# Decoder layer on one core: the samples go through the out-projection ahead of tile 7, and the first expert's gate and up matrices are loaded and split around the end of attention

## The chip, the cores and the metric

The kernel runs on one core of a Trainium2 chip. The metric is the device time of one execution in microseconds (us), lower is better; the number for a kernel is the median of its runs.

## What is computed

One inference step of a one-layer decoder with parallel head groups, for 1024 prompt tokens and 8 samples of one token each, model width 1024:

```python
def hybrid_layer(x, p, lam, lam_init, s0, past_k, past_v):
    ...
    h = rmsnorm(x, norm1)
    gq, gk, gv, gr, log_a, dq, dk, dv = project_heads(h, w_in, w_a2, b_a)
    gla_o, s_new = gla_chunked(gq, gk, gv, log_a, s0)
    gla_o = rmsnorm(gla_o, gla_g) * jax.nn.silu(gr).reshape(B, L, GLA_HEADS, GLA_DV)
    ...
    mix = jnp.concatenate([gla_o.reshape(B, L, GLA_V), diff_o.reshape(B, L, DIFF_V)], axis=-1)
    x = x + mix @ w_out
    x = x + hier_moe(rmsnorm(x, norm2), w_rg, b_rg, w_re, b_re, w_gate, w_up, w_down)
    return x, dk, dv, s_new
```

The line left out computes `diff_o`: causal attention with two softmax maps per head, for the samples over 1024 cached positions. `hier_moe` picks for each token one of 4 groups and in it 2 of 4 experts (16 experts of width 256 in all), and adds the gated outputs of the two. A last RMSNorm gives `y_prompt` and `y_sample`; new keys and values and the GLA states are outputs too.

## The kernel before

The 1024 prompt tokens are 8 tiles of 128 rows (t = 0 to 7); the 8 samples are tile 8, of 8 rows (`NT` is 8, `rows(t)` gives the rows). Every matrix product is made from two fp16 halves of each fp32 operand: a high part (a ScalarE copy), a low part (what is left, by VectorE), and three matmuls (`split_mm`, lines 2329 to 2331). Each engine has one program, written out by hand; waits on semaphores tie them together, so the order of the lines in an engine's program is the order of its work. All loads and stores named here but one are issued by SyncE (SP), in program order.

The stages are: input projection and GLA; attention; out-projection, norm and router; the routing of tokens to experts; the experts; the final norm. Attention runs over units u = 0 to 31 (`UN` is 32), four heads to a query tile, and each engine's loop goes on to u = `UN` + 9 or + 10 with the work that trails behind the units.

**Early tiles.** For tiles 0 to 5 (`EARLY` is 6) the out-projection, the residual (`add_early`), the norm, the split of h2, its transposes and the router product lie inside this loop. The product is `early_product`; h2 is split into `h2se`, which is the first 2048 columns of `w_reg`; TensorE transposes its high and its low part in turn (`early_transpose`, L2658) into one bank (bank 4), which ScalarE must empty after each (`read_transposed`, L1306); then comes `early_router`. Tile 5 is the last of these: its two transposes are at u = `UN` + 7 and + 8.

**Late tiles.** Tile 6 is multiplied at u = `UN` + 4 (`product`, both halves), tile 7 and the samples after the loop. For each, in turn: `add_x` (L2000) adds x; `x1_square` on ScalarE (L1289); the mean on VectorE (L1861); the root on GpSimd (L940); the scaled h2 (L2007); its high part on ScalarE (L1387) and low part on VectorE (L2016); 16 transposes (L2749), read by two ScalarE instructions (L1394, L1396); 24 router matmuls; `logits` (L1895). The samples' product is made in parts in four column groups (`product_parts`, L2346 and L2350), copied out half by half, by ScalarE (L1400) and by VectorE (L2033), and summed by `product_sum` (L2612, L2614). Routing starts (L2064) when the logits of all nine tiles are there.

**The first expert's weights.** `load_gate_up(0)` (L781) puts w_gate and w_up, 1 MB each, into the first 4096 columns of `w_reg`. These columns hold `h2se` and, before that, the staging of w_out, so SP waits first for the last write of `h2se` to DRAM (`s_h2o`). `split_gate_up(0, j)` makes the high part on ScalarE (L1368) and the low part on VectorE (L1987); both ScalarE splits wait for both matrices. The ScalarE program after the loop:

```python
            for t in range(EARLY, NT + 2):
                if t == NT - 1:
                    act.wait_ge(s_mT, MIXED + NT + 1)
...
                if t <= NT:
                    r = rows(t)
                    x1_square(t, x1[0:r, t])
...
                if t < EARLY + 2:
                    split_gate_up(0, t - EARLY)
```

The second expert's matrices and the first one's w_down are loaded when SP has issued the last write of h2 and of x1; their splits (L1373, L1464, L1465) and GpSimd's low parts (L961) come before the first expert's matmuls. GpSimd gathers the first expert's tokens when routing has given the list (L968); TensorE transposes them (L2793), ScalarE reads the transposes (L1414).

Of the kernel before, what the change touches and what calls it, by code (L numbers as in the profile page):

```python
# [15 lines left out]
ALU = mybir.AluOpType  # L16
# [7 lines left out]
NB = 8  # L24
# [72 lines left out]
DEC_AT = 21  # L97
KCH = 4 * NB
# [63 lines left out]
def build(nc, I, O):  # L162
    ctx = ExitStack()
    with ctx:
# [355 lines left out]
        REQ = [(kind, t) for _, kind, t in sorted(MEAN_AT)] + [("x", t) for t in range(EARLY, NT + 1)] \  # L520
# [68 lines left out]
        def hidden_before(e):  # L589

            return e - 1 if one_bank(e) and one_bank(e - 1) else e

# [75 lines left out]
        def _(sp):  # L668
# [138 lines left out]
            for t in range(EARLY, EARLY + 2):  # L807
                sp.dma_start(xr[:, t % 2], x_p[t]).then_inc(s_xr[t % 2], 16)
            for i in range(2):
                sp.wait_ge(s_h2o[i], 16 * (EARLY // 2))  # L810
            sp.wait_ge(s_h2T, 2 * EARLY)
            load_gate_up(0)
            for t in range(EARLY, NT + 1):
                if t + 2 <= NT:
                    sp.wait_ge(s_x1, 2 * (t + 1))
                    sp.dma_start(xr[0:rows(t + 2), t % 2], x_p[t + 2] if t + 2 < NT else x_s).then_inc(s_xr[t % 2], 16)
                if t >= 0:
                    sp.wait_ge(s_h2h, t + 1)
                    sp.wait_ge(s_h2l, t + 1)
                    sp.dma_start(h2d[1 + t * P:1 + t * P + rows(t)], h2s[0:rows(t), t % 2]).then_inc(s_h2o[t % 2], 16)  # L820
                    sp.dma_start(sumd[t * P:t * P + rows(t)], x1[0:rows(t), t]).then_inc(s_x1o, 16)
# [203 lines left out]
        def _(act):  # L1025
# [259 lines left out]
            def x1_square(t, x):  # L1285
                r = rows(t)
                act.wait_ge(s_x1, 2 * (t + 1))
# [20 lines left out]
            for u in range(UN + 10):  # L1308
# [46 lines left out]
                if u == DEC_AT:  # L1355
# [7 lines left out]
                    act.wait_ge(s_deca, 2 + H)  # L1363

# [10 lines left out]
            for t in range(EARLY, NT + 2):  # L1375
                if t == NT - 1:
                    act.wait_ge(s_mT, MIXED + NT + 1)
                    act.activation(mixh[:, 4:8, SEQ:T], ps[:, 7, 0:4 * NB].rearrange("p (k b) -> p k b", k=4),
                                   ACT.Copy).then_inc(s_mh, 1)
                if t <= NT:  # L1380
# [7 lines left out]
                if t > EARLY:  # L1388
# [3 lines left out]
                    if v >= EARLY + 2:  # L1392
                        act.wait_ge(s_rt, v - 1)
# [1547 lines left out]
```

## Time and profile before

| | |
|---|---|
| runs | 917.7 us median of 3 (916.82 to 920.81) |
| the profiled execution's own time | 914.89 us |
| its span, first to last instruction | 913.1 us |
| mean granted TensorE clock | 0.943 |
| TensorE matmul busy | 788.1 us, 86% |
| VectorE busy | 561.8 us, 62% |
| ScalarE busy | 444.9 us, 49% |
| GpSimd busy | 249.2 us, 27% |
| DMA | 154.70 MB, mean 169 GB/s |

The profile is of one execution; its times are from the start of the span. Busy shares are means over stages: the stretch that the change touches, from 577 to 634 us, is one in which TensorE, ScalarE, VectorE and the DMA queue wait for each other in turn.

### The profile page before, as it was taken

What the parts mean: (1) busy time and instruction counts of PE and PEld (TensorE: products, weight loads), DVE (VectorE), ACT (ScalarE), POOL (GpSimd) and SP (SyncE); (2) the same over time, 40 slices, a digit from 0 to 9 for tenths busy, and PEclk for the clock granted to TensorE, in tenths of its full rate; (3) what the DMA queues carried; (4) which work ended last, traced back from release to release, by engine and by line L of the source; (5) the groups of instructions that cost most, each with busy time, mean ns of one, the idle gap of its engine ahead of it and who ended that gap; (6) DMA issues with size and microseconds to landing.
All of it is one profiled execution on the core that took longest, in us unless ns stands there. A gap on an engine that the chain in (4) does not pass through costs nothing. (4 is left out here: it accounts for less than half of the span.)

```text
span 913.1 us, 16430 instructions
## 1 busy us (share of the span) xinstructions
PE 788.1 (86%) x6255; PEld 494.6 (54%) x6255; DVE 561.8 (62%) x921; ACT 444.9 (49%) x855; POOL 249.2 (27%) x170
## 2 busy tenths in 40 slices
PE   3999979959899989976999998882389999998785
PEld 2766634335546644423566665441277787676551
DVE  6643569775444632248688875245675677787748
ACT  5432012557662412236467675234435757777733
POOL 2112987721134000002001000000424453532204
PEclk8999989979999999997999999986579999999998
DMA  9415795501031368881011101153596989999864
GB/s 310 102 50 151 234 300 183 194 0 47 1 99 47 93 224 256 258 279 69 25 70 70 71 24 47 47 209 129 190 312 222 293 259 302 304 338 342 233 207 186
DMA packets 98691, 154.70 MB, mean 169 GB/s; under 512 B 13573, under 2 KB 63301, under 8 KB 98610
## 3 DMA queue, kind: packets, MB, share of 16 engines
q1 hardware_dynamic: 91266, 132.97, 43.8%
q0 software_dynamic: 5728, 16.94, 7.3%
q10 hardware_dynamic: 1616, 3.70, 1.1%
q8 instruction: 51, 0.84, 0.4%
q14 instruction: 30, 0.25, 0.1%
HBM read 128.97 MB, written 27.48 MB: 171 GB/s over the span
## 5 line engine op out<-in xcount | busy, mean ns | idle before, releaser
L912 POOL TENSOR_TENSOR kv<-kv,gt 128x1024 f32<-128x1024 f32 x32 | 80.6, 2540 | 50.3 <-DMA kv<-in_cache_k 50.2
L2329 PE MATMUL ps<-hT_reg,w_reg 128*128 128x344 f16 x288 | 90.1, 313 | 3.5 <-DVE hT_reg L1564 3.5
L2330 PE MATMUL ps<-hT_reg,w_reg 128*128 128x344 f16 x288 | 89.9, 312 | 0.0
L2331 PE MATMUL ps<-hT_reg,w_reg 128*128 128x344 f16 x288 | 89.9, 312 | 0.0
L940 POOL TENSOR_TENSOR rst<-rst,neghalf 128x1 f32<-128x1 f32 (+3 forms) x27 | 24.8, 918 | 225.9 <-DVE rst L1861 225.9
L980 POOL DMA_INDIRECT sum_scratch<-kv,dest x23 | 59.4, 2583 | 89.9 <-DMA sum_scratch<-kv,dest 78.3
L2329 PE MATMUL ps<-w_reg,hT_reg 128*128 128x512 f16 x192 | 73.1, 381 | 1.9 <-ACT kv L1161 1.9
L2330 PE MATMUL ps<-w_reg,hT_reg 128*128 128x512 f16 x192 | 73.0, 380 | 0.0
L2331 PE MATMUL ps<-w_reg,hT_reg 128*128 128x512 f16 x192 | 72.9, 380 | 0.0
L1880 DVE TENSOR_REDUCE mxs<-ps 128x1 f32<-128x640 f32 (+7 forms) x48 | 45.7, 952 | 29.9 <-PE ps L2688 29.8
L2329 PE MATMUL ps<-hT_reg,dg_reg 128*128 128x128 f16 (+5 forms) x256 | 54.1, 238 | 2.0 <-DVE hT_reg L2157 2.0
L1320 ACT ACTIVATE hT_reg<-ps,mxn 128x128 f32<-128x128 f32 (+7 forms) x64 | 47.2, 740 | 17.7 <-DVE mxn L1881 11.5
L2329 PE MATMUL ps<-hT_reg,mix_reg 128*128 128x128 f16 (+4 forms) x256 | 52.9, 236 | 3.0 <-DVE hT_reg L2157 3.0
L1605 DVE TENSOR_REDUCE gbc<-kv 128x16 f32<-128x1024 f32 x32 | 38.8, 1215 | 26.2 <-POOL kv L912 26.2
L2330 PE MATMUL ps<-hT_reg,dg_reg 128*128 128x128 f16 (+5 forms) x256 | 54.1, 237 | 0.0
L2330 PE MATMUL ps<-hT_reg,mix_reg 128*128 128x128 f16 (+4 forms) x256 | 52.9, 236 | 0.0
L2331 PE MATMUL ps<-hT_reg,mix_reg 128*128 128x128 f16 (+4 forms) x256 | 52.8, 235 | 0.0
L2329 PE MATMUL ps<-w_reg,mix_reg 128*128 128x512 f16 x128 | 51.0, 399 | 0.0
L2331 PE MATMUL ps<-w_reg,mix_reg 128*128 128x512 f16 x128 | 50.7, 396 | 0.0
L2330 PE MATMUL ps<-w_reg,mix_reg 128*128 128x512 f16 x128 | 50.6, 396 | 0.0
L1298 ACT ACTIVATE hT_reg<-ps 128x512 f32<-128x512 f32 (+3 forms) x48 | 23.5, 489 | 45.0 <-PE ps L2633 44.1
L1579 DVE TENSOR_SCALAR dg_reg<-ps 128x512 f32<-128x512 f32 (+2 forms) x16 | 9.9, 616 | 54.7 <-PE ps L2331 45.0
(429 smaller groups left out, 2085.6 us busy)
## 6 DMA issues: line engine op xcount, KB each, us to landing
kv<-in_cache_k SPq DMA_DIRECT2D x64, 256.0 KB, 3.4
w_reg<-in_w_gate SPq DMA_DIRECT2D x16, 1024.0 KB
w_reg<-in_w_up SPq DMA_DIRECT2D x16, 1024.0 KB
w_reg<-in_w_down SPq DMA_DIRECT2D x16, 1024.0 KB, 14.8
w_reg<-in_w_in SPq DMA_DIRECT2D x12, 1024.0 KB, 6.6
mix_reg<-in_cache_v SPq DMA_DIRECT2D x32, 256.0 KB, 3.0
kv<-in_cache_v SPq DMA_DIRECT2D x32, 256.0 KB, 3.0
mix_reg<-in_x_prompt SPq DMA_DIRECT2D x8, 512.0 KB, 8.5
```

The costliest lines, as they stand in the source:

```text
L912: pool.tensor_tensor(pg, pg, qbc[:, b % 2].unsqueeze(1).to_broadcast([P, 2, 512]), ALU.mult).then_inc(s_kq, 1)
L940: pool.tensor_tensor(rst[pr, cr], rst[pr, cr], neghalf[pr, cr], ALU.pow).then_inc(s_rs, 1)
L980: pool.indirect_dma_start(out=sumd[:, :], out_offset=bass.IndirectOffsetOnAxis(ap=dest[0:r, 2 * e + g:2 * e + g + 1], axis=0), in_=yb[0:r, ...
L1298: act.activation(wT[:, v % 2, 4 * f:4 * f + w], ps[:, 4, 0:P * w].rearrange("p (j q) -> p j q", j=w), ACT.Copy).then_inc(s_wTe, 1)
L1320: act.activation(prob[:, u % 3, m, 0:n], scores(u, m), ACT.Exp, scale=DK ** -0.5 * ISC2, bias=mxn[:, u % 2, m:m + 1], accum_out=rsum[:, i ...
L1579: dve.tensor_scalar(*plain_target(g, blk, j), plain_scale(g, blk), None, ALU.mult).then_inc(s_ev[BANK[u]], 1)
L1605: dve.tensor_reduce(dsc[:, b, 2 * s:2 * s + 2], kv4[:, s].rearrange("p (g m d) -> p g m d", g=2, m=8), AX, ALU.add).then_inc(s_kh, 1)
L1880: link(dve.tensor_reduce(mxs[:, u % 2, ms], sc, AX, ALU.max))
L2329: pe.matmul(out, lh, rh, start=start, stop=False)
L2330: pe.matmul(out, lh, rl, start=False, stop=False)
L2331: return pe.matmul(out, ll, rh, start=False, stop=stop)
```

## The change

Five things change, all between the end of attention and the start of routing.

1. A table, `LATE = (0, ..., 6, 8, 7)`, sets the order of the tiles from position 6 on: tile 6, the samples, tile 7. The semaphore counts go by position p.
2. w_gate of expert 0 is loaded into columns 2048 to 4096 of `w_reg` as soon as w_out is split, ahead of the early tiles' writes; ScalarE splits it at u = `UN` + 3, VectorE at `UN` + 4. w_up goes into the same columns when that is done and the h2 write of tile 5 and the x loads for tile 6 and the samples are issued; ScalarE splits it at `UN` + 6, VectorE at `UN` + 7. SP no longer waits for the `h2se` write to land ahead of it.
3. The samples' transposes of `dod`, `product_parts` and `product_sum` move into the loop (`UN` + 6, + 8, + 9), into banks 6, 2 and 3; so do `add_x` of tile 6 and the two copies of the parts.
4. `product` of tile 7 comes after the loop, half by half, with tile 6's transposes between the halves.
5. The order of the late norms, transposes and routers is written out.

```diff
+LATE = (*range(EARLY + 1), NT, NT - 1)
 KCH = 4 * NB
 KNAT = [NT] + list(range(NT))
...
+
+        def first_parts(lo):
+
+            return [(egl, eul)[j][0] if lo else (egh, euh)[j][0] for j in range(2)], \
+                mst[0][:, 2048:4096].rearrange("p (k f) -> p k f", k=KC), [egh[0], euh[0]]
...
                 sp.dma_start(xb[:, t], x_p[t]).then_inc(s_xr[t], 16)
+            sp.wait_ge(s_wol, KC // 2)
+            load("w_gate", 1, expert(0), 0, s_mw)
             for t in range(EARLY):
...
             sp.wait_ge(s_wTe, FILL0[UN])
             sp.wait_ge(s_pv, UN)
-            for t in range(EARLY, EARLY + 2):
-                sp.dma_start(xr[:, t % 2], x_p[t]).then_inc(s_xr[t % 2], 16)
-            for i in range(2):
-                sp.wait_ge(s_h2o[i], 16 * (EARLY // 2))
-            sp.wait_ge(s_h2T, 2 * EARLY)
-            load_gate_up(0)
-            for t in range(EARLY, NT + 1):
-                if t + 2 <= NT:
-                    sp.wait_ge(s_x1, 2 * (t + 1))
...
+            sp.dma_start(xr[:, 0], x_p[EARLY]).then_inc(s_xr[0], 16)
+            sp.dma_start(xr[0:NB, 1], x_s).then_inc(s_xr[1], 16)
+            sp.wait_ge(s_mlo, 1)
+            load("w_up", 1, expert(0), 0, s_mw)
+            for p in range(EARLY, NT + 1):
+                t = LATE[p]
+                if p + 2 <= NT:
+                    sp.wait_ge(s_x1, 2 * (p + 1))
+                    sp.dma_start(xr[:, p % 2], x_p[LATE[p + 2]]).then_inc(s_xr[p % 2], 16)
+                sp.wait_ge(s_h2h, p + 1)
+                sp.wait_ge(s_h2l, p + 1)
+                sp.dma_start(h2d[1 + t * P:1 + t * P + rows(t)], h2s[0:rows(t), p % 2]).then_inc(s_h2o[p % 2], 16)
+                sp.dma_start(sumd[t * P:t * P + rows(t)], x1[0:rows(t), t]).then_inc(s_x1o, 16)
...
+            def split_first(j):
+                dst, src, _ = first_parts(0)
+                act.wait_ge(s_mw[0], 16 * (j + 1))
+                act.activation(dst[j], src, ACT.Copy, scale=SC).then_inc(s_mh2, 1)
...
+                if u == UN + 3:
+                    split_first(0)
+                if u == UN + 6:
+                    act.wait_ge(s_mT, MIXED + NT + 1)
+                    act.activation(mixh[:, 4:8, SEQ:T], ps[:, 6, 0:4 * NB].rearrange("p (k b) -> p k b", k=4),
+                                   ACT.Copy).then_inc(s_mh, 1)
+                    split_first(1)
+                if u == UN + 8:
+                    x1_square(EARLY, x1[:, EARLY])
+                if u == UN + 9:
+                    act.wait_ge(s_sp, PARTS["out"])
+                    act.activation(gt[:, 0], ps[:, 2, :], ACT.Copy).then_inc(s_spe, 1)
...
+            h2_hi(EARLY)
+            x1_square(EARLY + 1, x1[0:NB, NT])
+            h2_hi(EARLY + 1)
+            read_late(EARLY)
+            read_late(EARLY + 1)
+            x1_square(NT, x1[:, NT - 1])
+            h2_hi(NT)
+            read_late(NT)
             act.wait_ge(s_h2, NT + 1)
...
+                if u == UN + 7:
+                    dve.wait_ge(s_mh, MIXED + NT + 1)
+                    dve.tensor_tensor(mixl[:, 4:8, SEQ:T], ps[:, 6, 0:4 * NB].rearrange("p (k b) -> p k b", k=4),
+                                      mixh[:, 4:8, SEQ:T], ALU.subtract).then_inc(s_ml, 1)
+                    add_x(EARLY)
+                if u == UN + 9:
+                    dve.wait_ge(s_sp, PARTS["out"] + 1)
+                    dve.wait_ge(s_spe, PARTS["out"])
+                    dve.tensor_copy(gt[:, 1], ps[:, 3, :]).then_inc(s_spe, 1)
...
+                if u in (UN + 4, UN + 7):
+                    split_first((u - UN) // 7)
...
-                if t >= EARLY + 2:
-                    logits(t - 2, 6)
+            norm_x1(EARLY)
+            scale_x1(EARLY)
+            h2_lo(EARLY)
+            add_x(EARLY + 1)
+            norm_x1(EARLY + 1)
...
+            add_x(NT)
+            norm_x1(NT)
+            logits(EARLY, 6)
+            scale_x1(NT)
+            h2_lo(NT)
+            logits(EARLY + 1, 6)
+            logits(NT, 6)
...
+                    product(EARLY, 0)
+                    product(EARLY, 1)
+                if u == UN + 6:
...
+                if u == UN + 8:
+                    product_parts()
+                if u == UN + 9:
                     product_sum()
...
+            product(NT, 0)
+            late_transpose(EARLY)
+            product(NT, 1)
+            late_transpose(EARLY + 1)
+            late_router(EARLY)
+            late_router(EARLY + 1)
+            late_transpose(NT)
+            late_router(NT)
```

Line numbers of the changed kernel are some 6 to 39 higher, as in the rows below.

ScalarE around the end of the loop. Here L1289 (after: L1301) is `x1_square`, L1306 (L1318) a read of tile 4's or 5's transposes, L1338 (L1350) attention squares, L1354 (L1366) the high part of `h2se`, L1368 (L1294) the split of a weight matrix, L1400 (L1387) the copy of the samples' first half. Before:

```order
L1289 ACTIVATE junk,ss<-kv 128x1024 [waits x1_squares,attn_squares,x_plus_mixer]
L1306 ACTIVATE kv<-ps 128x1024 [waits router_products,h2_transposed]
L1338 ACTIVATE junk,ss<-ps,rinv 128x128 [waits x1_squares,attn_squares,attn_out]
L1338 ACTIVATE junk,ss<-ps,rinv 128x128
L1306 ACTIVATE kv<-ps 128x1024 [waits h2_transposed]
L1354 ACTIVATE w_reg<-kv 128x1024 [waits h2_transposed,h2_out1,h2_normed]
L649 ACTIVATE mix_reg<-ps 128x4x128 [waits mix_transposed]
L1306 ACTIVATE kv<-ps 128x1024 [waits router_products,h2_transposed]
L1306 ACTIVATE kv<-ps 128x1024 [waits h2_transposed]
...
L1368 ACTIVATE dg_reg<-w_reg 128x2048 [waits gate_up_stage0]
```

After:

```order
L1301 ACTIVATE junk,ss<-kv 128x1024 [waits x1_squares,attn_squares,x_plus_mixer]
L1294 ACTIVATE dg_reg<-w_reg 128x2048 [waits gate_up_stage0]
L1318 ACTIVATE kv<-ps 128x1024 [waits router_products,h2_transposed]
...
L1318 ACTIVATE kv<-ps 128x1024 [waits h2_transposed]
L1366 ACTIVATE w_reg<-kv 128x1024 [waits h2_transposed,h2_out1,h2_normed]
L655 ACTIVATE mix_reg<-ps 128x4x128 [waits mix_transposed]
L1380 ACTIVATE mix_reg<-ps 128x4x8 [waits mix_transposed]
L1294 ACTIVATE dg_reg<-w_reg 128x2048 [waits gate_up_stage0]
L1318 ACTIVATE kv<-ps 128x1024 [waits router_products,h2_transposed]
L1301 ACTIVATE junk,ss<-dg_reg 128x1024 [waits x1_squares,attn_squares,x_plus_mixer]
L1318 ACTIVATE kv<-ps 128x1024 [waits h2_transposed]
L1387 ACTIVATE gt<-ps 128x512 [waits sample_parts]
```

One split now stands in front of the first read of tile 4's transposes, the other in front of the first read of tile 5's transposes; the second waits for w_up (the semaphore `gate_up_stage0`).

TensorE from tile 5's transposes on. L2329 (after: L2365) begins a product or router (`mix_reg` is a product, `wrh` a router), L2658 (L2690) are tile 5's transposes, L2350 (L2386) the samples' parts, L2612 and L2614 (L2644, L2646) their sum, L2749 (L2781) the late transposes. Before:

```order
L2658 MATMUL ps<-ident16,w_reg 128x128 [waits h2T_hi_read,probs_transposed_read,router_read,h2_lo,h2_hi]
...
L2658 MATMUL ps<-ident16,w_reg 128x128 [waits h2T_hi_read,probs_transposed_read,router_read,h2_lo,h2_hi]
...
L2329 MATMUL ps<-wrh,kv 128x20 [waits h2T_hi_read,router_read,probs_transposed_read,router_split]
...
L2329 MATMUL ps<-w_reg,mix_reg 128x512 [waits probs,x_plus_mixer,mix_lo,w_out_lo]
...
L2733 MATMUL ps<-ident,gs_reg 128x8 [waits decode_vector_steps]
...
L2749 MATMUL ps<-ident16,hT_reg 128x128 [waits h2T_hi_read,router_read,probs_transposed_read,x_plus_mixer,h2_lo,h2_hi]
...
L2350 MATMUL ps<-w_reg,mix_reg 8x512 x24
...
L2350 MATMUL ps<-w_reg,mix_reg 8x512 x24
L2612 MATMUL ps<-gt,sel8 8x512 [waits sample_parts_read]
L2614 MATMUL ps<-gt,sel8 8x512 [waits sample_parts_read]
```

After:

```order
L2690 MATMUL ps<-ident16,w_reg 128x128 [waits h2T_hi_read,probs_transposed_read,router_read,h2_lo,h2_hi]
...
L2690 MATMUL ps<-ident16,w_reg 128x128 [waits h2T_hi_read,probs_transposed_read,router_read,h2_lo,h2_hi]
...
L2386 MATMUL ps<-w_reg,mix_reg 8x512 x24
...
L2386 MATMUL ps<-w_reg,mix_reg 8x512 x24
L2365 MATMUL ps<-wrh,kv 128x20 [waits h2T_hi_read,router_read,probs_transposed_read,router_split]
...
L2644 MATMUL ps<-gt,sel8 8x512 [waits sample_parts_read]
L2646 MATMUL ps<-gt,sel8 8x512 [waits sample_parts_read]
L2365 MATMUL ps<-w_reg,mix_reg 128x512 [waits x_plus_mixer,probs,mix_lo]
...
L2781 MATMUL ps<-ident16,hT_reg 128x128 [waits h2T_hi_read,router_read,probs_transposed_read,x_plus_mixer,h2_lo,h2_hi]
...
L2365 MATMUL ps<-w_reg,mix_reg 128x512 [waits x_plus_mixer,probs,mix_lo]
```

Before, tile 7's product stood right behind tile 5's router and ahead of the samples; now the samples' parts and sum stand between, and all of it is behind tile 5's second transposes.

## Rows read from the trace of the kernel before

**Rows 1.** The page: the chain that ended last, shares of the span by engine
```profile
PE 20%; DVE 6%; DMA 5%; ACT 4%; issue 2%; SPq 1%; POOL 0%; DVEq 0%; ACTq 0%; POOLq 0%
```
**Rows 2.** The chain in order of time, 593 to 634 us: start, length, what
```profile
593.26 1.24 DVE w_reg L1924
594.56 2.94 DMA h_scratch<-w_reg
...
597.98 9.91 DMA w_reg<-in_w_up
607.91 1.92 ACT dg_reg L1368
...
612.06 1.29 DVE dg_reg L2000 x2
613.38 1.16 ACT junk L1289 x2
...
634.18 0.18 DVE lg L1895
```
**Rows 3.** Timeline of ScalarE: start, length, line, form, idle before and releaser
```profile
595.23 1.02 ACT L1306 ACTIVATE kv<-ps 128x1024 f16<-128x1024 f16 x1 [0.99 <-PE ps L2658]
...
616.70 1.06 ACT L1387 ACTIVATE hT_reg<-hT_reg 128x1024 f16<-128x1024 f32 x1 [2.17 <-DVE hT_reg L2007]
617.66 1.01 ACT L1394 ACTIVATE hT_reg<-ps 128x1024 f16<-128x1024 f16 x1
```
**Rows 4.** Timeline of TensorE, 579 to 622 us
```profile
579.88 0.61 PE L2658 MATMUL ps<-ident,w_reg 128*128 128x128 f16 x8 [2.70 <-ACT kv L1306]
...
596.51 0.61 PE L2658 MATMUL ps<-ident,w_reg 128*128 128x128 f16 x8 [1.31 <-ACT kv L1306]
...
611.75 0.38 PE L2330 MATMUL ps<-w_reg,mix_reg 128*128 128x512 f16 x1
611.96 0.38 PE L2331 MATMUL ps<-w_reg,mix_reg 128*128 128x512 f16 x1
...
612.62 1.07 PE L2749 MATMUL ps<-ident,hT_reg 128*128 128x128 f16 x16
613.52 0.38 PE L2346 MATMUL ps<-zer 128*128 128x512 f16 x1
...
615.55 1.47 PE L2350 MATMUL ps<-w_reg,mix_reg 128*8 128x512 f16 x24
620.12 1.02 PE L2612 MATMUL ps<-gt,sel 128*8 128x512 f32 x2 [3.11 <-ACT gt L1400]
```
**Rows 5.** Timeline of VectorE: the copy of the samples' second half
```profile
620.17 0.69 DVE L2033 COPY gt<-ps 128x512 f32<-128x512 f32 x1 [3.51 <-ACT gt L1400]
```
**Rows 6.** SP's queue: issues of DMAs, start and length of the issue
```profile
594.97 1.21 SPq L808 DMA_DIRECT2D hT_reg<-in_x_prompt  x2
...
632.30 0.42 SPq L781 DMA_DIRECT2D w_reg<-in_w_down  x1
```
**Rows 7.** Windows: stretch, length, busy of PE, PEld, DVE, ACT, POOL; PEclk, DMA share, GB/s
```profile
580.90:584.10 3.20, 3.20 (x9) 1.03 (x7) 1.32 (x6) 1.59 (x2) 1.02 (x1) 0.50 0.02 5
...
599.10:604.50 5.40, 5.40 (x18) 1.88 (x15) 2.83 (x5) 1.64 (x3) 0.55 (x1) 0.50 1.05 368
...
661.10:665.90 4.80, 4.80 (x29) 4.07 (x30) 4.80 (x1) 0.00 (x0) 2.76 (x1) 0.50 1.08 361
```
**Rows 8.** DMA issues of 560 to 660 us (KB each, us to landing); landing of w_out
```profile
w_reg<-in_w_down SPq DMA_DIRECT2D x2, 1024.0 KB, 6.8
h_scratch<-w_reg SPq DMA_DIRECT2D x2, 512.0 KB, 2.9
hT_reg<-in_x_prompt SPq DMA_DIRECT2D x2, 512.0 KB, 5.2
```
```profile
DMA to landing us min/median/max: 5.0/7.0/8.6
```
**Rows 9.** Timeline of ScalarE: the first read of the first expert's tokens
```profile
657.77 0.86 ACT L1414 ACTIVATE hT_reg<-ps 128x832 f16<-128x832 f16 x1 [5.38 <-PE ps L2796]
```

More of the change, by code:

```diff
@@ L1890, in add_early, with logits, split_first, add_x @@
                                          ALU.add).then_inc(s_x1, 1)
-            def logits(v, bank):
+            def logits(p, bank):
+                v = LATE[p]
                 r = rows(v)
-                dve.wait_ge(s_rt, v + 1)
+                dve.wait_ge(s_rt, p + 1)
                 dve.scalar_tensor_tensor(lg[0:r, v], ps[0:r, bank, 0:NG + NE], ISC2, br[0:r], ALU.mult,
                                          ALU.add).then_inc(s_rtr, 1)
+            def split_first(j):
+                dst, src, hi = first_parts(1)
+                dve.wait_ge(s_mh2, j + 1)
+                dve.scalar_tensor_tensor(dst[j], src, SC, hi[j], ALU.mult, ALU.subtract).then_inc(s_mlo, 1)
+            def add_x(p):
+                t = LATE[p]
+                r = rows(t)
+                dve.wait_ge(s_xr[p % 2], 16 * (p // 2 + 1))
+                for half in range(2):
+                    cs = slice(512 * half, 512 * half + 512)
+                    dve.wait_ge(s_om, 2 * p + half + 1)
+                    dve.scalar_tensor_tensor(x1[0:r, t, cs], ps[0:r, 2 * (p % 2) + half, :], ISC2, xr[0:r, p % 2, cs],
+                                             ALU.mult, ALU.add).then_inc(s_x1, 1)
             for u in range(UN + 11):
@@ new lines, in _ @@
+            norm_x1(EARLY)
[3 more added lines that the diff above has]
+            norm_x1(EARLY + 1)
+            scale_x1(EARLY + 1)
+            h2_lo(EARLY + 1)
+            dve.wait_ge(s_x1o, 16 * EARLY)
+            dve.tensor_scalar(iom, iof[:, 0:4], -64.0, None, ALU.add)
+            dve.tensor_scalar(iof_p, iof[:], SCL, None, ALU.mult)
+            dve.tensor_scalar(iof_c, iof[:, 0:COLS], P * SCL, None, ALU.mult)
+            for c in range(2):
+                dve.tensor_scalar(r_tv[:, 9 * c:9 * c + 9], tokid[:], 1.0, None, ALU.add)
@@ new lines, in late_router @@
+            def late_router(p):
+                r = rows(LATE[p])
+                pe.wait_ge(s_rtr, p)
+                pe.wait_ge(s_hTh, EARLY + p + 1)
+                for k in range(KC):
+                    ins = split_mm(ps[0:r, 6, 0:NG + NE], h2T[:, p % 2, 0, k, 0:r], h2T[:, p % 2, 1, k, 0:r],
+                                   wrh[:, k], wrl[:, k], k == 0, k == KC - 1)
+                ins.then_inc(s_rt, 1)
+            product(NT, 0)
+            late_transpose(EARLY)
+            product(NT, 1)
```

201 lines of the change are left out of this document (66 added, 135 removed).

## The prediction

> **What bounds the kernel.** I read the page first, then the chain of waits, then the stretch that the change touches. The chain that ended last is split over many short pieces: TensorE has 20% of the span, DMA 5%, ScalarE 4% [rows 1]; no engine bounds the whole. Of the change's stretch the chain in order of time says this: tile 5's low part (593.26), its write to DRAM, w_gate and w_up (till 607.91), the first split, add_x of tile 7 (612.06), then norms and samples until the last logits at 634.18, when routing starts [rows 2]. The reader is to see two things. The wait for the weights ends at 607.9 on ScalarE, but tile 7's product runs under it and ends at 612.2 [rows 4]: TensorE does 12 us of needed work while the weights come. And everything behind 634 (routing, gather, experts) starts from the last logits, so the change is worth what it moves that point, 1 to 1. I sum that shift against the profiled execution (914.9 us) and put it on the median of the runs (917.7), 2.8 us higher.
>
> **The change, part by part.**
>
> *The early load of w_gate, issued beside tile 0's work.* It adds one issue to SP and 1 MB in a stretch where the queue is nearly idle; nothing waits for it. Cost 0; its cover is over 100 us of attention.
>
> *First split (w_gate) in front of the read of tile 4's transposes.* ScalarE's queue is in order, and TensorE already stands idle 2.70 us for that read [rows 4]. The split takes 1.92 us, by the split of the same form [rows 2], so tile 4's second transposes and tile 6's product start 1.9 later. After the idle time of today the clock was at 0.50, the 1.2 GHz level, from 580.9 to 584.1 [rows 7]; with 1.9 more of idle time I let the low stretch reach 2 us further, at half speed 0.8 to 1.0 us. Sum +2.7 (ends: 1.9 if the low stretch doesn't grow, 3.4 if it lasts the 5.4 us of the second one in rows 7). VectorE's split, 2.3 us, lies under tile 6's product. Tile 4's router and tile 5's low part are behind that product: 593.26 becomes 596.0.
>
> *Load of w_up.* SP issues it behind the tile 5 write (594.56 before, 597.3 now) and two x loads; those took 1.6 us of issue before [rows 2, 6], so w_up is issued at about 598.7. When it lands no row shows. Early end: the fastest load of this size took 5.0 us from issue [rows 8], giving 603.7. Late end: before, 3.70 MB (512 + 1024 + 32 + 2048 KB) took 13.35 us from the write's issue to ScalarE's start [rows 2]; at 368 GB/s [rows 7] the bytes are 10.0 of it and 3.3 are fixed; now it is 2.13 MB, 5.8 + 3.3 = 9.1, giving 606.4. I take 605.5, that is 6.8 us from issue, the w_down row [rows 8], the nearest: 1 MB behind small transfers.
>
> The Trainium skill (DMA: Bandwidth & Descriptors, Anatomy of one DMA) puts a DMA at about 2.0 us fixed plus its bytes at 436 GB/s. By it, an estimate, the 2.13 MB would land at 604.2 and the total below would be 1.3 us less; for the loads of before it would give 10.5 us where the trace has 13.35, so I go by the rows.
>
> *Second split, in front of the read of tile 5's first transposes.* This is the step that decides. Before, ScalarE made that read at 595.23 [rows 3] and TensorE's second transposes of tile 5 began at 596.51 [rows 4]. Now ScalarE waits for w_up ahead of it: 605.5, split 1.9, read 0.9, hop 0.3, so TensorE goes on at 608.6. Queued behind those transposes are the samples' parts, tile 5's router, the samples' sum and tile 7's product: TensorE is idle from about 599.8 to 608.6. Had w_up been there, it would have gone on at 599.2.
>
> *TensorE from 608.6.* Transposes 0.6. Parts: 613.52 to 617.0 before, 3.4 us [rows 4]. Clock: after long idle times it came back late, 5.4 and 4.8 us into dense work [rows 7], so about 5 us at half speed, 2.5 us lost; ends 0 and 3.4 (all the parts at half speed). That is 615.1. VectorE's copy 0.7 and a hop [rows 5] with tile 5's router beside it, the sum of two halves 1.9 (620.12 to 622.0) [rows 2, 4]: 617.8. Tile 7's product, 48 matmuls at 0.21 [rows 4] = 10.4, with tile 6's 16 transposes between the halves, 0.9: 629.1.
>
> *The tail.* From the product's end: add of the second half 0.75; square to scaled h2, 3.3 (613.38 to 616.70) [rows 2, 3]; high part 1.0; low part 1.3; 16 transposes 1.0; two reads 1.9 [rows 3]; router 0.9. Sum 10.2: last logits at 639.3. Before, the last tile was the samples, whose transposes and reads are short; now it is a full tile, and the samples' own chain (done by about 630) is hidden. Tile 6's norm and split lie under the parts and the product. 639.3 - 634.2 = +5.1 us.
>
> *The removed waits* (SP's for the landing of the tile 5 write, the norm chain held by the second split of before) are inside this sum: the weights come 2.4 us earlier than at 607.9, yet more now stands behind them.
>
> *Behind the last h2.* The write ahead of w_down and the second expert's matrices is now a full tile's, 1 MB with x1, instead of 64 KB: 2.8 us at 368 GB/s. It is hidden: ScalarE is idle 5.38 us ahead of the first token read [rows 9]. If that cover were gone each us more would count fully.
>
> Total: 914.9 + 5.1 = 920.0 in the profiled execution's terms, **922.8 us** on the median.
>
> **The rivals.**
>
> *The stall is short (about no change).* w_up lands at the early end (-1.8), the low clock costs 1 or less (-1.5 to -2.5), the first split only its 1.9 (-0.8). Shift 0 to +4, 918 to 922, most likely 920. For it: the queue is otherwise empty. Against: rows 7 show late returns of the clock twice.
>
> *Weights in time, faster.* If w_up were in by 599.5, TensorE would go on at 599.2 instead of 608.6 and keep its clock: 5.1 - 9.4 - 2.5 = -6.8, 910.9 us. With the clock kept, a landing before 602.9 (2.6 us ahead of 605.5) makes the kernel faster, one before 598.3 by over 0.5%. Against it: it is issued only at 598.7, and no row lands 1 MB in 3.3 us. Something I hold too long in the tail could also give part of it.
>
> *The clock stays down, slower by more.* The parts use 8 columns of the array each and are followed by a pause for the copies; if the clock doesn't come back until the middle of tile 7's product, the parts cost 3.4 instead of 2.5 and its first 24 matmuls 5.2 more: +11, 929 us. For it: at 599.1 the low level held for 5.4 us of full work. Against: 3.2 us sufficed at 580.9. The Trainium skill (TensorE: Matmul & The Clock Gate, HAM oscillation) says that a wait for a DMA between bursts of matmuls puts the array back at the slow clock, which the following burst then pays; by that rule this change, which puts TensorE behind the load, is worse than its bytes.
>
> *The second expert's loads come too late.* If they slip by over 5.4 us instead of 2.8 the token reads wait: another 2 us, 925.
>
> That the change doesn't do what it says is excluded by the order of instructions.
>
> **Chances.** Forecast (shift 4.6 to 8) 0.36; short stall 0.33; clock stays down 0.14; late loads 0.05; faster 0.12. About 0.5%, 4.6 us, is what a measurement of this kernel can tell from no change. So: faster 0.12, same 0.33, slower 0.55. The range takes in all bounds of the unknown costs (shift 0 to +8) and most of the clock rival, and leaves out the gain: 917.0 to 928.5.
>
> **What would show it.** Right: ScalarE waits some 7 us or more for w_up ahead of tile 5's first read; TensorE idle before tile 5's second transposes, with a PEclk of 0.50 for the parts; tile 7's product from about 618 to 629; last logits near 639. Wrong: w_up landed when ScalarE reaches its split; no idle time of TensorE before the transposes; the last logits before 634; or a shift behind 640 that differs from the one at the logits.

## The result, and the profile after

| | before | after |
|---|---|---|
| median of 20 runs each, us | 917.9 | 924.2 |
| profiled execution: span, us | 913.1 | 920.8 |
| square of tile 5 starts, us | 577.57 | 580.72 |
| last logits, us | 634.18 [rows 2] | 642.71 |
| the first gather, us | 650.40 | 658.94 |

The changed kernel is slower: 1.0076 times the kernel before, 95% interval 1.0055 to 1.0096, that is 7.0 us (5.0 to 8.8). The forecast was 922.8. Ratios and medians, here and below, leave out the few executions that took over 1.5% longer than the fastest of the same kernel.

The two profiled executions already differ by 3.15 us where tile 5's square starts; 1.8 us of it (the x loads for tile 0 are at 415.03 and 416.86) arise before any changed instruction runs, the other 1.3 between these loads and tile 0's sum write, where the new w_gate load runs (run 9 comes back to it). So I count every kernel from its own square of tile 5 on: to the last logits that is 56.6 us before and 62.0 after, **+5.4**. Behind the last logits hardly anything moves: the gather follows 16.22 us later before and 16.23 after, and from the last logits to the end of the span it is 278.9 and 278.1.

ScalarE's timeline of the changed kernel (start, length, line, form, idle before and releaser):

```profile
580.72 1.06 ACT L1301 ACTIVATE junk<-kv 128x1024 f32<-128x1024 f32 x1 [2.10 <-DVE kv L1911]
581.78 1.89 ACT L1294 ACTIVATE dg_reg<-w_reg 128x2048 f16<-128x2048 f32 x1
583.58 1.00 ACT L1318 ACTIVATE kv<-ps 128x1024 f16<-128x1024 f16 x1
...
599.08 0.19 ACT L1380 ACTIVATE mix_reg<-ps 128x32 f16<-128x32 f32 x1
608.50 1.91 ACT L1294 ACTIVATE dg_reg<-w_reg 128x2048 f16<-128x2048 f32 x1 [9.23 <-DMA w_reg<-in_w_up]
610.31 1.01 ACT L1318 ACTIVATE kv<-ps 128x1024 f16<-128x1024 f16 x1
```

The two L1294 rows are the new splits. The first stands between tile 5's square and the read of tile 4's transposes. The second waits 9.23 us for w_up, and the read of tile 5's transposes (L1318), which before began at 595.23 [rows 3], is behind it at 610.31. TensorE's timeline says what that does:

```profile
584.83 0.90 PE L2690 MATMUL ps<-ident,w_reg 128*128 128x128 f16 x8 [4.50 <-ACT kv L1318]
...
611.60 1.01 PE L2690 MATMUL ps<-ident,w_reg 128*128 128x128 f16 x8 [11.46 <-ACT kv L1318]
...
612.97 2.73 PE L2386 MATMUL ps<-w_reg,mix_reg 128*8 128x512 f16 x24
615.63 0.41 PE L2382 MATMUL ps<-zer 128*128 128x512 f16 x1
615.97 1.47 PE L2386 MATMUL ps<-w_reg,mix_reg 128*8 128x512 f16 x24
...
637.90 1.86 PE L2781 MATMUL ps<-ident,hT_reg 128*128 128x128 f16 x16 [3.61 <-issue]
```

These are tile 4's and tile 5's second transposes (2.70 and 1.31 us of idle time before, [rows 4]; now 4.50 and 11.46), the samples' parts and tile 7's transposes. The 24 matmuls of the first half of the parts take nearly twice as long as the same 24 of the second half. The windows show the clock (columns as in [rows 7]):

```profile
600.00:605.00 5.00, 0.14 (x3) 0.00 (x0) 0.27 (x3) 0.00 (x0) 0.00 (x0) 0.71 0.89 281
605.00:610.00 5.00, 0.00 (x0) 0.00 (x0) 1.15 (x2) 1.50 (x1) 0.00 (x0) 0.50 0.77 249
610.00:615.00 5.00, 3.40 (x29) 1.54 (x33) 2.29 (x1) 3.38 (x5) 0.00 (x0) 0.50 0.01 3
615.00:620.00 5.00, 5.00 (x62) 1.65 (x55) 1.84 (x4) 0.60 (x1) 0.55 (x1) 0.93 0.00 0
...
635.00:640.00 5.00, 1.86 (x16) 1.63 (x16) 1.66 (x3) 1.25 (x2) 0.00 (x0) 0.62 0.26 106
```

From 600 to 610 no compute engine has more than 1.5 us of work in either 5. What all wait for is in SP's queue and in VectorE's timeline:

```profile
599.50 0.32 SPq L812 DMA_DIRECT2D h_scratch<-w_reg  x1
599.91 0.38 SPq L815 DMA_DIRECT2D hT_reg<-in_x_prompt  x1
600.35 0.73 SPq L816 DMA_DIRECT2D hT_reg<-in_x_sample  x1
601.13 0.38 SPq L787 DMA_DIRECT2D w_reg<-in_w_up  x1
```

```profile
604.86 1.29 DVE L1933 SCALAR_TENSOR_TENSOR dg_reg<-ps,hT_reg 128x512 f32<-128x512 f32 x2 [4.73 <-DMA hT_reg<-in_x_prompt]
...
642.71 0.18 DVE L1918 SCALAR_TENSOR_TENSOR lg<-ps,br 128x20 f32<-128x20 f32 x1 [4.84 <-PE ps L2367]
```

w_up is issued at 601.13 and taken at 608.50, 7.4 us later and 9.0 after tile 5's write was issued. The first VectorE row is a wait that I had not written down: `add_x` of tile 6 waits 4.73 us for its x load.

### The profile page after: what moved, and what is told of

It is laid out like the page before. It is cut to its first block and busy times, and to the rows that moved or that the text cites. A ratio compares the mean times of both kernels' runs of the same rounds, so it can differ in the third digit from the quotient of the medians.

```text
span 920.8 us, 16427 instructions
## 1 busy us (share of the span) xinstructions
PE 792.5 (86%) x6255; PEld 497.5 (54%) x6255; DVE 559.1 (61%) x921; ACT 444.8 (48%) x855; POOL 253.2 (27%) x170
## 5 line engine op out<-in xcount | busy, mean ns | idle before, releaser
L2365 PE MATMUL ps<-hT_reg,w_reg 128*128 128x344 f16 x288 | 90.2, 313 | 2.7 <-DVE hT_reg L1586 2.7
L986 POOL DMA_INDIRECT sum_scratch<-kv,dest x23 | 63.6, 2765 | 83.6 <-DMA sum_scratch<-kv,dest 69.2
L2365 PE MATMUL ps<-w_reg,hT_reg 128*128 128x512 f16 x192 | 72.9, 380 | 1.9 <-ACT kv L1167 1.9
L2365 PE MATMUL ps<-hT_reg,mix_reg 128*128 128x128 f16 (+4 forms) x256 | 52.6, 235 | 3.3 <-DVE hT_reg L2193 3.3
L2365 PE MATMUL ps<-hT_reg,dg_reg 128*128 128x128 f16 (+5 forms) x256 | 53.9, 237 | 1.4 <-DVE hT_reg L2193 1.4
L2365 PE MATMUL ps<-w_reg,mix_reg 128*128 128x512 f16 x128 | 50.2, 392 | 0.0
L2366 PE MATMUL ps<-w_reg,mix_reg 128*128 128x512 f16 x128 | 50.0, 391 | 0.0
L2367 PE MATMUL ps<-w_reg,mix_reg 128*128 128x512 f16 x128 | 49.8, 389 | 0.0
L974 POOL DMA_INDIRECT hT_reg<-h_scratch,tok x25 | 26.4, 1056 | 62.2 <-DVE tok L2162 24.9
```

What stands on the lines that cost most here:

```text
L974: pool.indirect_dma_start(out=xg[0:r, e % 2, g, :], out_offset=None, in_=h2d[:, :], in_offset=rows_at, bounds_check=T, oob_is_err=False).t ...
L986: pool.indirect_dma_start(out=sumd[:, :], out_offset=bass.IndirectOffsetOnAxis(ap=dest[0:r, 2 * e + g:2 * e + g + 1], axis=0), in_=yb[0:r, ...
L2365: pe.matmul(out, lh, rh, start=start, stop=False)
L2366: pe.matmul(out, lh, rl, start=False, stop=False)
L2367: return pe.matmul(out, ll, rh, start=False, stop=stop)
```

## The experiments

All are edits of the changed kernel but the early weights alone, which start from the kernel before. The ratio is to the kernel before on the same chip. **S to low** is the time from the start of tile 5's square to the start of its low part in the profiled execution, **S to L** that to the last logits.

| run | ratio (95%) | S to low | S to L |
|---|---|---|---|
| kernel before | 1 | 15.7 | 56.6 |
| changed kernel | 1.0076 (1.0055 to 1.0096) | 17.5 | 62.0 |
| w_up issued first | 0.9955 (0.9933 to 0.9978) | 18.5 | 53.3 |
| second split late | 1.0022 (0.9998 to 1.0046) | 18.5 | 56.2 |
| first split later | 1.0059 (1.0036 to 1.0083) | 15.7 | 60.2 |
| TensorE kept busy | 1.0048 (1.0024 to 1.0072) | 18.4 | 61.6 |
| order alone, splits in the way | 1.0029 (1.0004 to 1.0054) | 14.0 | 58.2 |
| the same, x first | 1.0022 (0.9993 to 1.0051) | 14.0 | 58.2 |
| early weights alone | 0.9990 (0.9964 to 1.0017) | 14.0 | 54.3 |
| all early | 0.9912 (0.9880 to 0.9945) | 14.0 | 48.1 |
| order alone, splits out of the way | 0.9925 (0.9895 to 0.9955) | 14.0 | 50.1 |
| all early, w_gate load later | 0.9863 (0.9833 to 0.9893) | 15.7 | 48.2 |
| all early, again | 0.9900 (0.9847 to 0.9952) | 14.0 | 48.1 |
| w_gate load later, again | 0.9868 (0.9813 to 0.9923) | 15.7 | 49.7 |

The third column falls into groups. With no split in front of tile 4's read it is 14.0 us in six profiles and 15.7 in four, as the clock holds or drops under tile 6's product (0.50 from 580.9 to 584.1 in the profile of before, [rows 7]; 1.00 from 584 to 594 in that of the early weights alone). With the split in front it is 17.5 once and 18.4 to 18.5 three times.

Two things limit what this column says. No kernel shows both values: all early has 14.0 twice, the same with the later load 15.7 twice, so whether 14.0 or 15.7 is chance or belongs to the kernel is not shown. And the 1.7 us are not carried on one for one: in the new order of tiles the first 24 matmuls of the samples' parts took 2.7 us in all five profiles with 14.0, and 1.47 and 2.56 in the two with the later load.

**1. w_up issued first.** Is it the wait?

```diff
...
+                if t == EARLY - 1:
+                    sp.wait_ge(s_mlo, 1)
+                    load("w_up", 1, expert(0), 0, s_mw)
                 sp.wait_ge(s_h2h, t + 1)
...
-            sp.wait_ge(s_mlo, 1)
-            load("w_up", 1, expert(0), 0, s_mw)
```

> One edit to the changed kernel: SyncE issues the w_up load as soon as the first split is done, ahead of tile 5's write of h2, instead of behind that write and two x loads. The order of ScalarE, TensorE and VectorE is that of the change. My theory, that the wait for w_up ahead of the read of tile 5's first transposes (9.23 us of ScalarE, 11.46 us of TensorE idle in front of tile 5's second transposes) is what the change costs: w_up is issued at about 589 and lands before 597, ScalarE's second split starts when its own order allows (about 599.5) with no idle time for the DMA, TensorE goes on about 7 to 9 us earlier and keeps more of its clock for the parts; the time falls by 9 to 13 us against the changed kernel, to 911 to 915 us, below the kernel before. Rival A, the new order of tiles and the first split cost it: no more than 3 us come back, 921 to 924 us. Rival B, the clock is lost anyway since TensorE still stands idle in front of tile 5's second transposes: about 8 us come back, 916 us.

ScalarE's timeline, that of this run:

```profile
601.45 0.19 ACT L1381 ACTIVATE mix_reg<-ps 128x32 f16<-128x32 f32 x1
601.52 1.91 ACT L1295 ACTIVATE dg_reg<-w_reg 128x2048 f16<-128x2048 f32 x1
603.33 1.03 ACT L1319 ACTIVATE kv<-ps 128x1024 f16<-128x1024 f16 x1
```

and TensorE's:

```profile
604.60 0.61 PE L2691 MATMUL ps<-ident,w_reg 128*128 128x128 f16 x8 [2.09 <-ACT kv L1319]
...
605.36 2.73 PE L2387 MATMUL ps<-w_reg,mix_reg 128*8 128x512 f16 x24
```

No idle time is left ahead of the second split, and S to L falls by 8.7 us; against the changed kernel the ratio falls by 1.2% (11 us). The wait is the cost and rival A falls: same order, same splits, only the issue moved, and the kernel is faster than before. The clock did not come back with it, as rival B had it: the first half of the parts still took 2.73 us. In size the ratio is nearer to the theory's 9 to 13, S to L nearer to rival B's 8.

**2. Second split late.** The load stays late, but neither the read of tile 5's transposes nor the copy of the parts is queued behind it any more.

```diff
                                    ACT.Copy).then_inc(s_mh, 1)
-                    split_first(1)
...
                     act.activation(gt[:, 0], ps[:, 2, :], ACT.Copy).then_inc(s_spe, 1)
+                    split_first(1)
...
```

> One edit to the changed kernel: the loads stay where they are, but ScalarE makes the high part of w_up behind its copy of the samples' parts, and VectorE the low part behind the low part of tile 6's h2, so that nothing of the out-projection is queued behind the wait for w_up. My theory, that the price is not the late load itself but what stands behind it in ScalarE's queue: TensorE's idle time in front of tile 5's second transposes falls from 11.46 us to under 3 us, and 7 to 11 us come back less 1 to 2 us for the splits in their new place: 914 to 918 us. Rival A, the cost is the new order of tiles: 922 us or more. Rival B, the bytes of w_up are in the way of the x load that add_x of tile 6 waits for (VectorE waited 4.73 us for it in the changed kernel): no more than 4 us come back, 920 us or more, and VectorE still waits for x.

TensorE's idle time in front of tile 5's second transposes is down to that of before, but another one follows the parts:

```profile
603.00 0.61 PE L2691 MATMUL ps<-ident,w_reg 128*128 128x128 f16 x8 [1.31 <-ACT kv L1318]
...
603.75 1.47 PE L2387 MATMUL ps<-w_reg,mix_reg 128*8 128x512 f16 x24
...
605.47 1.47 PE L2387 MATMUL ps<-w_reg,mix_reg 128*8 128x512 f16 x24
```

```profile
610.37 0.17 PE L2366 MATMUL ps<-wrh,kv 128*128 128x20 f16 x1 [3.43 <-ACT kv L1318]
```

VectorE's `add_x` of tile 6, and with it ScalarE's square, the second read and the copy of the parts, wait for x:

```profile
606.74 1.29 DVE L1933 SCALAR_TENSOR_TENSOR dg_reg<-ps,hT_reg 128x512 f32<-128x512 f32 x2 [5.06 <-DMA hT_reg<-in_x_prompt]
```

5.8 us come back in S to L (5.0 by the ratio), less than the 7 to 11 that I expected. Theory and rival B both have a part: without the wait in ScalarE's queue the x load is the next thing that is late. Some of the 5.8 is the clock, which stayed up here (1.47 for the first 24 matmuls of the parts, 2.73 in the changed kernel).

**3. First split later.** `split_first(0)` moves to u = `UN` + 5 on both engines.

```diff
-                if u == UN + 3:
+                if u == UN + 5:
                     split_first(0)
...
-                if u in (UN + 4, UN + 7):
+                if u in (UN + 5, UN + 7):
                     split_first((u - UN) // 7)
```

> One edit to the changed kernel: the first split (w_gate) moves on ScalarE and on VectorE from ahead of tile 4's second reads to UN + 5, behind the reads and into an idle stretch of ScalarE. My estimate put 2.7 us on this split (1.9 of it the split itself, 0.8 the lower clock). By it, tile 4's second transposes and tile 6's product start 1.9 us earlier and the time falls by 1.9 to 3.4 us, to 921 to 922 us. Rival A, the wait for w_up takes it all: w_up can be issued only behind the first low part, which is now later (about 593), but still ahead of SyncE's write of tile 5, so it is issued 2 us earlier with it or not at all earlier; in the second case nothing comes back, 924 us. Rival B, the first split cost more than its size by the clock: 5 us or more come back, 919 us.

S to L falls by 1.8 us, 1.6 by the ratio: 0.0017, within the uncertainty of either. The time to the low part shows the split itself: against the profile of before the split costs 1.8 to 2.8 us, which is the term of the forecast, 2.7; but group mean against group mean, 18.2 against 14.7, it costs 3.5, since the kernel without it keeps its clock in six profiles of ten. The wait for w_up just moves along (9.11 us).

**4. TensorE kept busy.** 48 matmuls of zeros fill its idle time.

```diff
+                if u == UN + 8:
+                    pe.wait_ge(s_x1, 2 * EARLY)
+                    for _ in range(48):
+                        pe.matmul(ps[:, 5, :], zer16[:], mixh[:, 0, 0:512], start=True, stop=True)
```

> One edit to the changed kernel: in its idle time in front of tile 5's second transposes TensorE makes 48 matmuls of zeros (128 x 512 each, into a bank that nobody reads before it is written again; the output is the same), 10.2 us at the upper clock and 20.5 at the lower, so that it isn't idle when w_up has landed. The wait stays as it is. My theory, that 2.5 us of the +5.1 were the clock: the parts and the product run at the upper level, 1.9 to 2.5 us come back, 921.5 to 922.5 us, unless the matmuls of zeros begin at the lower clock and run past the wait, which would show as TensorE busy with them beyond 611.6. Rival A, the clock costs nothing here: 924 us. Rival B, the clock cost reaches into tile 7's product and behind: 4 us or more come back.

```profile
605.00:610.00 5.00, 4.25 (x20) 1.75 (x18) 0.21 (x1) 2.16 (x2) 0.00 (x0) 1.00 0.49 164
610.00:615.00 5.00, 4.08 (x66) 1.80 (x67) 2.16 (x2) 3.21 (x5) 0.00 (x0) 1.00 0.01 3
```

```profile
598.72 10.52 PE L2756 MATMUL ps<-mix_reg,zer 128*128 128x512 f16 x48
610.92 0.61 PE L2690 MATMUL ps<-ident,w_reg 128*128 128x128 f16 x8 [1.68 <-ACT kv L1318]
...
611.67 1.47 PE L2386 MATMUL ps<-w_reg,mix_reg 128*8 128x512 f16 x24
```

The clock is at 1.00 and both halves of the parts take 1.47 us. From tile 5's second transposes to the last logits it is 29.2 us instead of 31.1, so the clock cost 1.9; S to L falls by only 0.4, since in this run the transposes began 1.5 us later after the square (tile 6's product stayed at the low clock longer, and w_up took 9.6 us from tile 5's write instead of 9.0). By the ratio 2.6 us come back, with 3 either way, so the size rests on the two profiles. The Trainium skill (TensorE: Matmul & The Clock Gate, HAM oscillation) says that TensorE slows down after a wait for a DMA and that the next burst pays; the trace agrees on the wait (0.50 above, 1.00 here). But the first half of the parts took 2.73 us also in runs 1 and 7, with no DMA waited for and 2.09 and 1.31 us of idle time ahead of the transposes; after the 1.31 us of run 2 it took 1.47. What decides between the two stays open.

**5. The order alone, and 6. the early weights alone.** Run 5 takes the changed kernel's order and loads both matrices where the kernel before does:

```diff
-            sp.wait_ge(s_mlo, 1)
-            load("w_up", 1, expert(0), 0, s_mw)
+            for i in range(2):
+                sp.wait_ge(s_h2o[i], 16 * (EARLY // 2))
+            sp.wait_ge(s_h2T, 2 * EARLY)
+            load_gate_up(0)
...
+            split_gate_up(0, 0)
             h2_hi(EARLY)
+            split_gate_up(0, 1)
             x1_square(EARLY + 1, x1[0:NB, NT])
...
+            split_gate_up(0, 0)
             scale_x1(EARLY)
             h2_lo(EARLY)
+            split_gate_up(0, 1)
             add_x(EARLY + 1)
...
```

The second hunk is ScalarE's, the third VectorE's.

> The new order of tiles without the early weights: w_gate and w_up are loaded where the kernel before loads them (both behind tile 5's write has landed, into the first 4096 columns), ScalarE splits them behind the samples' parts and behind tile 6's high part, VectorE in front of tile 6's scaled h2 and in front of add_x of the samples. My theory now, that the new order by itself gains and the early weights lose it: no split stands in front of the reads of tile 4 and tile 5, TensorE goes through transposes, parts and sum in some 7 to 8 us behind tile 5's low part and then through tile 7's product; from the square of tile 5 to the last logits about 50 us, where the kernel before has 56.6 and the changed one 62.0. That is 6 to 8 us faster than the kernel before, 0.7 to 0.9%. Rival A, the order of tiles costs and the early weights pay (what the change seems made for): from square to last logits 57 us or more, no faster than before. Rival B, VectorE's two splits (4.6 us) hold tile 6's and the samples' h2 back and TensorE waits between the halves of tile 7's product: 53 to 56 us, within 0.5% of before.

My theory missed: 58.2 us, slower than before. I had put the splits in front of tile 6's h2, and its transposes stand between the halves of tile 7's product on TensorE:

```profile
603.67 1.91 ACT L1389 ACTIVATE dg_reg<-w_reg 128x2048 f16<-128x2048 f32 x1 [3.69 <-DMA w_reg<-in_w_up]
```

```profile
611.54 1.87 PE L2780 MATMUL ps<-ident,hT_reg 128*128 128x128 f16 x16 [3.95 <-issue]
```

The load is waited for, VectorE's split follows at 605.61, tile 6's scaled h2 only at 607.82, and TensorE idles 3.95 us in the middle of the product: my own placement made the same mistake as the change. The number lies in rival A's range (57 or more), but the mechanism is rival B's, only larger than its 53 to 56. The run beside it, with the x loads ahead of tile 5's write as well:

> The new order of tiles with the weights at their old place, as in the run beside it, and the x loads of tile 6 and the samples issued ahead of tile 5's write of h2. My theory, that x is the next wait: add_x of tile 6 no longer waits for a load, and up to 2 us come back against the run beside it if the parts' copies are held by it (ScalarE's square of tile 6 stands ahead of its copy of the parts). Rival, TensorE's parts bound it: the same as the run beside it, within 0.3%, though VectorE's wait for x is gone.

VectorE's wait for x is gone and nothing comes back (58.2 again), but not for the rival's reason: the weights were the bound of both. Run 6 keeps the old order and makes the weights early (`split_first(0)` at `UN` + 5, w_up ahead of tile 5's write, `split_first(1)` behind tile 6's high part):

> The early weights without the new order: the order of tiles of the kernel before, w_gate loaded and split early (at UN + 5, in an idle stretch of ScalarE and VectorE), w_up issued ahead of tile 5's write and split by ScalarE behind tile 6's high part; VectorE's second split stays in its old place. My theory, that the kernel before hides the wait for its weights under tile 7's product: the time doesn't move by more than the ScalarE split that falls away, 0 to 2 us faster than before, 55 to 57 us from the square of tile 5 to the last logits. Rival A, the late weights were what bound the kernel before (its chain goes through them till 607.9): add_x of tile 7 starts 3 us or more earlier and the time falls by 3 us or more. Rival B, the 1 MB load beside tile 0's work costs: slower than before by 1 us or more, all of it in front of the square of tile 5.

0.9990 and 54.3 us, 2.3 less than before and below the 55 to 57 that I expected; 1.7 of the 2.3 are the clock under tile 6's product (S to low), which leaves 0.6 us for the edit, within the 0 to 2 of my theory. Rival A falls, although the chain of before ran through the weights until 607.9: tile 7's product was under that wait.

**7. All early.** The x loads and w_up ahead of tile 5's write, the first split at `UN` + 5, and:

```diff
                 if u == UN + 8:
+                    split_first(1)
                     x1_square(EARLY, x1[:, EARLY])
```

> The changed kernel with four places mended: the x loads and the w_up load are issued ahead of tile 5's write of h2, the first split is at UN + 5, and ScalarE's second split stands behind the read of tile 5's first transposes. By my theory each of them takes away what it put on the path: 2.7 us for the first split, 9 for the wait, 1.9 for the second split in front of the read, and up to 3 for x (VectorE waited 3.87 us for it with w_up issued early). From the square of tile 5 to the last logits about 48 to 50 us, 12 to 14 less than the changed kernel; the time 6 to 8 us below the kernel before (0.7 to 0.9%). Rival A, TensorE's own work bounds this stretch once the wait is gone: 52 to 53 us, as with w_up alone issued early (53.3), 0.4 to 0.5% below the kernel before.

```profile
597.64 0.61 PE L2691 MATMUL ps<-ident,w_reg 128*128 128x128 f16 x8 [0.64 <-issue]
599.56 0.61 PE L2691 MATMUL ps<-ident,w_reg 128*128 128x128 f16 x8 [1.31 <-ACT kv L1319]
...
600.49 2.73 PE L2387 MATMUL ps<-w_reg,mix_reg 128*8 128x512 f16 x24
```

48.1 us and 0.9912: 8 us faster than before. This and the next ones beat both kernels.

**8. The order alone, once more.** Now VectorE's splits stand behind the samples' low part and between the last two logits, ScalarE's behind the high parts, and x is early:

> The new order of tiles, no early weights, and this time no instruction of the out-projection queued behind a split: x loads ahead of tile 5's write; w_gate and w_up loaded at the place of the kernel before; ScalarE splits them behind tile 6's and behind the samples' high part, VectorE behind the samples' low part and, for the second, between the samples' logits and tile 7's, where it has waited 4.8 us in every run. In the two runs before this one the splits stood in front of tile 6's h2 and TensorE waited for it between the halves of tile 7's product. My theory, that it is never the load but what is queued behind the wait for it: from the square of tile 5 to the last logits 48 to 50 us, as with all early (48.05), and 0.7 to 0.9% faster than the kernel before, without one weight loaded early. Rival A, the weights of the old place come too late for any order: 53 us or more, TensorE waits between the halves of tile 7's product again. Rival B, the w_gate and w_up splits now collide with routing: the logits come after 48 to 50 us but the first gather is more than 16.2 us behind them.

```profile
608.66 1.06 ACT L1403 ACTIVATE hT_reg<-hT_reg 128x1024 f16<-128x1024 f32 x1 [4.23 <-DVE hT_reg L2049]
610.82 1.91 ACT L1390 ACTIVATE dg_reg<-w_reg 128x2048 f16<-128x2048 f32 x1 [1.11 <-DMA w_reg<-in_w_up]
```

The weights are still waited for, 1.11 us, but no one waits behind. 50.1 us and 0.9925: the new order gives most of the gain with no weight loaded early. Against the run with x first, where the loads and the order of tiles are the same, the new place of the splits alone gives 8.1 us in S to L. (The old order with x early and the splits out of the way was not run, so "order" here includes these two.) The 2 us against run 7 are VectorE's first split and the constants behind it, which run until 621.0, while tile 7's product ends at 619.6.

**9. The w_gate load.** The prediction priced it at nothing. In run 7's kernel it moves behind tile 3's write, then both ran once more on one chip:

```diff
-            sp.wait_ge(s_wol, KC // 2)
-            load("w_gate", 1, expert(0), 0, s_mw)
...
                 sp.dma_start(h2d[1 + t * P:1 + t * P + P], h2se[:, t % 2]).then_inc(s_h2o[t % 2], 16)
+                if t == 3:
+                    load("w_gate", 1, expert(0), 0, s_mw)
```

> The all early kernel with one thing more: the w_gate load is issued behind tile 3's write of h2, some 100 us later than beside tile 0's work, still far ahead of its split. My prediction priced the load beside tile 0's work at nothing, but in the seven profiles with it the square of tile 5 began at 573 to 584 us, 580.4 on average, and in the three without it at 575.6 to 577.6. If the load costs nothing there: the same time as all early, 0.988 to 0.995 of the kernel before. Rival, the load beside tile 0's work holds up x loads or the early tiles: 2 to 4 us come back, 0.985 to 0.988 of the kernel before, and the square of tile 5 begins near 577 us.

> The all early kernel a second time, now on the same chip as the one with the later w_gate load. The first pair stood at 0.9912 and 0.9863, on different chips, while their profiles agree from tile 0's add to tile 5's square (127.03 and 127.01 us) and from there to the last logits (48.05 and 48.17). If the w_gate load beside tile 0's work costs nothing, as my prediction had it and as these stretches say: this kernel and the next lie within 0.3% of each other. If it costs by a way that the two profiles don't show: this one is 0.4% or more slower than the next.

> The kernel with the later w_gate load a second time, beside the all early one. Load costs nothing: within 0.3% of it. Load costs 2 to 4 us: 0.4% or more faster.

The first ratio, 0.9863, lies in the range of the rival, which had the load cost 2 to 4 us. Side by side the medians are 906.0 for all early and 906.2 with the later load, ratios 0.9900 and 0.9868. The medians say no difference, the ratios 0.3%, and the first pair stood 0.5% apart. The profiles don't show a cost. From the x loads for tile 0 to its sum write, the stretch in which the load runs, the eight profiles with it take 33.8 to 36.8 us, 35.7 on average, the six without it 33.8 to 36.7, 35.4 on average; from there to tile 5's square all fourteen take 127.0. So the prediction's price of nothing is borne out to some 0.3 us where the load runs; what the two ratios lean by, 3 to 4.5 us, has no place in the profiles, and its cause stays open.

## Why the prediction was right, and where its terms were off

- **First split in front of tile 4's read, +2.7.** 1.8 in the profile after, 2.7 to 2.8 in the three other runs with the split there, against the one profile of before; 3.5 in the mean over all profiles. In the profiled pair the term was 0.9 too large; whether it was too small for the medians is not shown, since part of what a higher clock gives in that stretch is lost again in the samples' parts.
- **Landing of w_up.** From the start of tile 5's square, forecast and measured: issue 21.1 and 20.4, taken 27.9 and 27.8. The 6.8 us from issue were 7.4. That the landing is right to 0.1 is luck: the issue came 0.7 earlier, as the first split cost less in this profile, and the load took 0.6 longer. The late end of my bounds, 9.1 from tile 5's write, is what the three waits show (9.0, 8.9 and 9.6). The estimate by the Trainium skill (DMA: Bandwidth & Descriptors, Anatomy of one DMA), 6.9 from that write, was too short by 2 us; the fit there is of one DMA that GpSimd issues, and here SyncE issues four, one behind the other.
- **TensorE goes on at 608.6** (31.0 behind the square): 30.9. That this wait decides is shown by run 1, where it alone was taken away and the sign changed.
- **Clock, 2.5.** Run 4 gives 1.9: the low clock ended with the first half of the parts. Mis-sized by 0.6.
- **Tail, 10.2.** This was 11.4. I took the last tile's 16 transposes at 1.0 us [rows 4]; after 3.6 us of idle time TensorE made them at the low clock in 1.9, which is 0.9 of the 1.2. Half of this error is cancelled by that of the clock term, again by luck, so that the shift is +5.4 for +5.1.
- **Cost-free parts.** VectorE's first split and the later loads of the second expert were hidden, as said: logits to gather is unchanged, and ScalarE idles 5.49 us ahead of the first token read (5.38 before, [rows 9]).
- **Missed without harm:** the x load for tile 6, behind tile 5's write. In the changed kernel it lay under the wait for w_up; in run 2 it cost about 3 us of idle time on TensorE. The rival "weights in time" was priced at -6.8; run 1, its case, gave -3.3 in S to L: tile 5's second transposes began 0.9 us later after the square than priced, the clock did not stay up in the parts (some 1.4), and the tail was 1.2 longer. The late x left VectorE only 0.49 us of idle time in front of its copy of the parts.
- The clock rival (down until the middle of tile 7's product) did not happen: 1.00 from 620 to 635. The time itself, 924.2, is 1.4 above the forecast, and 7.0 above before where the profiled pair gives 5.4. The 5.4 lies inside the interval of 5.0 to 8.8. By S to low the profile of before is 1.0 us above its group's mean and the one after 0.7 below its own, which would make it 7.1, an estimate; but such a difference was not carried on to the last logits in the later-load kernel (15.7 and 48.2, beside 14.0 and 48.1), so what makes up the 1.6 us stays open.

## What to carry to other kernels

Don't ask first when a load lands, but what is queued behind the instruction that waits for it, on its engine and on the engines that wait for that one. With the same loads and the same order of tiles, the same two splits gave 58.2 us from square to logits in one place (the run with x first) and 50.1 in another (run 8). And a change that makes room by a new order of work may owe its gain to the order alone: measure its halves apart before keeping both.

## What the runs showed of the hardware

TensorE's low clock did not need a long idle time: in all early it had 1.31 us idle and two groups of 8 short transposes ahead of the parts, and their first 24 matmuls took 2.73 us instead of 1.47. Nor do these idle times settle it: with the same 1.31 us ahead of the same transposes they took 1.47 in run 2 and in the first run of the later w_gate load, and 2.56 to 2.73 in the six other profiles with these idle times, all early among them. And profiles differ where no edit touches them: from the x loads for tile 0 to its sum write 33.8 to 36.8 us over the runs, and the 14.0 or 15.7 us above, even for kernels that are the same in that stretch. One profiled pair can so be 1.7 or even 3 us off in a single stretch.
